# A mixed decoder layer: the first up unit's weight splits moved between the output stage's residuals, two statistics placed later, early loads and one split reordered

### What does this kernel compute?

```python
def _mem_kv(mem, g_mem, w_mem_kv):                      # memory stages (mk, mv)
    kv = (_rmsnorm(mem, g_mem) @ w_mem_kv).reshape(B, mem.shape[1], 2, MX_HEADS, MX_DH)
    return kv[:, :, 0], kv[:, :, 1]

def _layer(x, ...):
    h = _rmsnorm(x, g_attn)
    z = h @ w_in                                        # s, qk, v, u, gates, ...
    ...                                                 # three branches, gated and summed
    x = x + merged @ w_out                              # output stage
    a, b = jnp.split(_rmsnorm(x, g_ffn) @ w_up, 2, axis=-1)   # up units
    x = x + (jax.nn.silu(a) * b) @ w_down               # down
    return x, ...
# then a last _rmsnorm. D_MODEL 1024, D_FF 2816, 512 prompt + 64 sample rows = 576 columns, 256 memory rows
```

### Which lines change?

The first up unit's sums go one after the other without waiting for the output stage's panels, the third and fourth into buffers that are free then (`cp`, `rms_b`). Its pair load comes two panels earlier. Its high and low splits are issued one at a time, the low ones between a tile's residual add and the wait for ScalarE's scaled tile. The second norm's column sums and broadcast stand after products 3 and 5 of that unit (before: 1 and 3), and VectorE's part of them inside the unit. The first norm's column sums and broadcast stand after panels 0 and 2 of mv (before: at the end of mk and after panel 1 of mv), the broadcast in another bank. At the start, weight panels 2 and 3 are loaded between the loads of x. The split of down's second panel is issued after four more g tiles.

```diff
@@ -298,6 +298,8 @@
         def pair_s(j, i):
+            if isinstance(i, int) and i == QK and j >= 3:
+                return cp[:, :, :].rearrange("p a n -> p (a n)")[:, 0:KW] if j == 3 else rms_b[:, 0:KW]
             return w_sum[:, j - 3, :] if j >= 3 else (w_sum_q if early_unit(i) else w_sum_b)[:, j, :]
@@ -585,10 +587,13 @@
             sp.dma_start(b_sel[:, :], bias_select).then_inc(sel_loaded, 16)
-            for c in range(4):
+            for c in range(2):
                 load_x(c, x_loaded[c])
+            for c in range(2):
+                load_w(2 + c, c, 0)
+                load_x(2 + c, x_loaded[2 + c])
             sp.dma_start(pages[:, :], page_table).then_inc(pages_loaded, 16)
-            stream(2, FIRST["s"] + 4, 0)
+            stream(4, FIRST["s"] + 4, 0)
@@ -702,10 +707,10 @@
                 load_x(c, x_loaded[c])
-            stream(FIRST["w_out"] + 2, FIRST["w_out"] + 6)
+            stream(FIRST["w_out"] + 2, FIRST["w_out"] + 4)
             sp.wait_ge(o_lo_done, 4 * KT)
             load_pair(QK, 1, STREAM_AT["up"])
-            stream(FIRST["w_out"] + 6, FIRST["down"])
+            stream(FIRST["w_out"] + 4, FIRST["down"])
             sp.wait_ge(w_lo_done, FIRST["down"])
@@ -750,7 +755,7 @@
                 if n_cols == T:
-                    nc.scalar.activation(rms_b[:, 0:SEQ], bank(5), ACT.Copy)
+                    nc.scalar.activation(rms_b[:, 0:SEQ], bank(7 if count == 1 else 5), ACT.Copy)
                     nc.scalar.activation(rms_b[:, SEQ:T], bank(6)[:, 0:NS], ACT.Copy).then_inc(rms_ready, 1)
@@ -823,7 +828,7 @@
                         x_hi_tile(k)
-                if n == 1:
+                if n == 2:
                     rms_out(1, T)
@@ -853,6 +858,8 @@
                     out = gate[:, c * HT:(c + 1) * HT] if early_unit(i) else cp[:, c, :]
+                if c == 0 and isinstance(i, int) and i == QK:
+                    act.wait_ge(pair_lo_done, NJ * QK + 4)
                 nc.scalar.activation(out, pair_bank(j, i, s), ACT.Copy, scale=scale).then_inc(pair_copied, 1)
@@ -1129,6 +1136,9 @@
                     split_hi(p + 2, u)
+                if n >= KT - 2:
+                    act.wait_ge(mm_done, p + 1)
+                    hi_of(n - 3, QK, 1)
                 act.wait_ge(acc_free[u], FIRST["w_out"] // 2 + n // 2 + 1)
@@ -1149,13 +1159,8 @@
                     resid_square(n, u, 2, tile)
-                if n == KT - 3:
-                    for j in (0, 1, 2):
-                        hi_of(j, QK, 1)
-                if n == KT - 2:
-                    act.wait_ge(mm_done, FIRST["down"] - 1)
-                    for j in (3, 4):
-                        hi_of(j, QK, 1)
+                if 2 <= n < 5:
+                    hi_of(n - 2, QK, 1)
             act.wait_ge(mm_done, FIRST["down"])
@@ -1185,9 +1190,6 @@
                     hi_of(6, i + 1, 1 - s)
-                else:
-                    act.wait_ge(pair_mm, NJ * i + 7)
-                    split_hi(FIRST["down"] + 1, 1)
@@ -1205,6 +1207,8 @@
             for k in range(G_LATE, FT):
+                if k == G_LATE + 4:
+                    split_hi(FIRST["down"] + 1, 1)
                 if k == 13:
@@ -1348,13 +1352,13 @@
                     lam_columns()
-                if n == 7:
-                    norm_stats(1, T)
             for n in range(KT):
...
                 split_lo(p + 2, u)
+                if n == 0:
+                    norm_stats(1, T)
                 if n == 2:
@@ -1694,6 +1698,10 @@
                 nc.vector.tensor_tensor(halves(x_tile), acc_t(u), halves(x_tile), ALU.add).then_inc(acc_free[u], 1)
+                if n >= 3:
+                    if n in (4, 5):
+                        dve.wait_ge(pair_sum, 4 * QK + n - 2)
+                    lo_of(n - 3, QK, 1)
                 dve.wait_ge(x_gained, n + 1)
@@ -1721,11 +1729,7 @@
                 add_square(n, u, 2)
-                if n >= KT - 3:
-                    if n < KT - 1:
-                        first_lows(QK, n - (KT - 3))
             first_lows(QK, 2)
-            norm_stats(2, T)
@@ -1744,6 +1748,8 @@
                 nc.vector.tensor_tensor(a[:, HT:T], square[:, 0:HT], pair_bank(3, i, s), ALU.add).then_inc(pair_out, 1)
+                if first:
+                    norm_stats(2, T)
                 if not last:
@@ -1768,9 +1774,7 @@
                 nc.vector.tensor_tensor(g_tile[:, 0:HT], gate[:, 0:HT], pair_bank(6, i, s), ALU.mult).then_inc(pair_out, 1)
-                if last:
-                    split_lo(FIRST["down"] + 1, 1)
-                else:
+                if not last:
                     lo_of(6, n, t)
@@ -1788,6 +1792,8 @@
             for k in range(G_LATE, FT):
+                if k == G_LATE + 4:
+                    split_lo(FIRST["down"] + 1, 1)
                 if k == 13:
@@ -1899,7 +1905,7 @@
                     wait(pool, pair_sum, 4 * i + j - 1)
-                    if j == 3:
+                    if j == 3 and panels_end:
                         pool.wait_ge(mm_done, panels_end - 1)
@@ -1987,7 +1993,7 @@
             pool.wait_ge(mm_done, FIRST["w_out"])
-            first_sums(QK, FIRST["down"])
+            first_sums(QK, 0)
@@ -2084,7 +2090,9 @@
                 elif n_cols == T:
-                    nc.tensor.matmul(bank(5), ones, flat[:, 0:SEQ], start=True, stop=True)
+                    if count == 1:
+                        pe.wait_ge(lam_ready, 1)
+                    nc.tensor.matmul(bank(7 if count == 1 else 5), ones, flat[:, 0:SEQ], start=True, stop=True)
                     last = nc.tensor.matmul(bank(6)[:, 0:NS], ones, flat[:, QT * P + P - NS:QT * P + P],
@@ -2134,22 +2142,23 @@
                     norm_bcast(0, MEM)
-                if n == 7:
-                    norm_stats(1, T)
             for n in range(KT):
...
                 panel(FIRST["mv"] + n, u, m_hi, m_lo, n=MEM, nc_=1)
+                if n == 0:
+                    norm_stats(1, T)
                 if n == 1:
+                    pe.wait_ge(stat_ready, 2)
+                if n == 2:
                     norm_bcast(1, T)
-                if n == 2:
-                    pe.wait_ge(rms_ready, 2)
                 if n:
...
                 pe.wait_ge(nat_done, KT - 1)
+            pe.wait_ge(rms_ready, 2)
             turning("s", h_hi, h_lo, KT, first_tile=h_tile, before_turn=last_mv)
@@ -2492,9 +2501,9 @@
                 product(j, QK, 1, first=True)
-                if j == 1:
+                if j == 3:
                     norm_stats(2, T)
-                if j == 3:
+                if j == 5:
                     norm_bcast(2, T)
```

### What did one profiled run look like?

How to read it: one execution, slowest core, us unless ns; L and a number is a source line. 1 busy time by engine, 2 the same in 40 slices (tenths; PEclk the granted TensorE clock), 3 DMA queues, 4 the chain that set the end, 5 groups by cost and what they waited for, 6 DMA issues and landing times.

```text
span 1335.9 us, 25775 instructions
## 1 busy us (share of the span) xinstructions
PE 1307.6 (98%) x9986; PEld 1237.1 (93%) x9986; DVE 726.6 (54%) x1271; ACT 546.5 (41%) x1062; POOL 127.2 (10%) x157
## 2 busy tenths in 40 slices
PE   8899999999999999999999999998999999999997
PEld 8889999999888888988988889997999999999997
DVE  6656785333566522322344333567888888863333
ACT  5443653113567722212322343255555555552220
POOL 3677000000010100000000000001000000000001
PEclk9999999999999999999999999998999999999998
DMA  6545223524122297857597122331222222122221
GB/s 233 167 151 189 96 95 112 160 93 148 58 90 75 90 294 240 268 191 254 198 332 289 42 64 81 115 128 63 96 94 93 93 90 94 60 89 93 81 94 71
DMA packets 82092, 179.16 MB, mean 134 GB/s; under 512 B 5869, under 2 KB 40941, under 8 KB 80982
## 3 DMA queue, kind: packets, MB, share of 16 engines
q1 hardware_dynamic: 77750, 158.31, 34.7%
q10 hardware_dynamic: 2496, 12.58, 2.7%
q0 software_dynamic: 1760, 7.08, 1.6%
HBM read 166.13 MB, written 14.18 MB: 135 GB/s over the span
## 4 chain that ended last, share of the span: by engine, by line
PE 62%; issue 31%; DVE 3%; POOL 2%; ACT 1%; DMA 1%; POOLq 0%; SPq 0%; ACTq 0%; DVEq 0%
PE acc L2012 42%; PE acc L2187 7%; PE ps L2267 2%; PE ps L2248 2%; PE ps L2324 1%; PE ps L2301 1%; PE ps L2432 1%; POOL ssum L1859 1%; PE ps L2448 1%; PE ps L2258 1%; PE ps L2399 1%; PE ps L2039 1%; PE ps L2209 1%; PE ps L2381 1%; DVE w_lo L1242 0%
## 5 line engine op out<-in xcount | busy, mean ns | idle before, releaser
L1242 DVE TENSOR_TENSOR w_lo<-w_raw,w_hi 128x1024 fp32r<-128x1024 f32 x128 | 160.9, 1257 | 298.5 <-ACT w_hi L733 298.0
L2012 PE MATMUL acc<-h_hi,w_hi 128*128 128x288 f32 x896 | 208.0, 314 | 2.5 <-POOL h_lo L1839 2.4
L733 ACT ACTIVATE w_hi<-w_raw 128x1024 fp32r<-128x1024 f32 x128 | 135.2, 1056 | 168.2 <-PE acc L2514 74.9
L2012 PE MATMUL acc<-h_lo,w_hi 128*128 128x288 f32 x896 | 193.0, 297 | 0.0
L2012 PE MATMUL acc<-h_hi,w_lo 128*128 128x288 f32 x896 | 192.8, 297 | 0.0
L2012 PEld LDWEIGHTS acc<-h_hi,w_hi 128*128 128x128 f32 x896 | 142.8, 190 | 13.8 <-issue 9.1
L2012 PEld LDWEIGHTS acc<-h_hi,w_lo 128*128 128x128 f32 x896 | 144.3, 189 | 0.0
L2012 PEld LDWEIGHTS acc<-h_lo,w_hi 128*128 128x128 f32 x896 | 144.2, 189 | 0.0
L2187 PE MATMUL acc<-xs_lo,w_hi 128*128 128x288 f32 x352 | 104.9, 298 | 0.0
L2187 PE MATMUL acc<-xs_hi,w_lo 128*128 128x288 f32 x352 | 104.8, 298 | 0.0
L2187 PE MATMUL acc<-xs_hi,w_hi 128*128 128x288 f32 x352 | 104.4, 297 | 0.0
(11 more groups left out here) (388 smaller groups left out, 2929.0 us busy)
## 6 DMA issues: line engine op xcount, KB each, us to landing
w_raw<-w_stream SPq DMA_DIRECT2D x158, 512.0 KB, 3.6
v_pg<-cache_v SPq DMA_DIRECT2D x32, 512.0 KB, 4.7
w_raw_b<-w_stream SPq DMA_DIRECT2D x22, 512.0 KB, 4.2
k_even<-cache_k SPq DMA_DIRECT2D x16, 512.0 KB, 7.1
k_odd<-cache_k SPq DMA_DIRECT2D x16, 512.0 KB, 6.7
km_pg<-mem_k ACTq DMA_DIRECT2D x6, 1024.0 KB, 6.4
vm_pg<-mem_v ACTq DMA_DIRECT2D x6, 1024.0 KB, 6.8
x_sb<-xT SPq DMA_DIRECT2D x8, 576.0 KB, 5.9
```

Source lines behind the costliest of these rows:

```text
L733: nc.scalar.activation(w_hi[:, u, :], w_raw[:, u, :], ACT.Copy).then_inc(w_hi_done, 1)
L1242: nc.vector.tensor_tensor(w_lo[:, u, :], w_raw[:, u, :], w_hi[:, u, :].bitcast(F32), ALU.subtract)\
L2012: last = nc.tensor.matmul(acc[a][:, c, 0:n], w[:, u, k * P:(k + 1) * P], x[:, k0 + k, c * n:(c + 1) * n], start=start and k == 0 and t == ...
```

### What were the times without the change?

| what | before |
|---|---|
| median time (3 runs) | 1335.94 us |
| profiled execution, own time | 1337.81 us |
| its span in the profile | 1335.9 us, mean granted TensorE clock 0.990 |
| TensorE busy | 1307.6 us (98%) |
| VectorE, ScalarE, GpSimd busy | 726.6 us (54%), 546.5 us (41%), 127.2 us (10%) |
| TensorE waits: w_lo in the memory and s stages | 4.0 us in all, 4 times, longest 1.8 |
| TensorE waits: column sums, output joint; memory joint | 2.8 us once (VectorE ssum); 2.3 us once (GpSimd ssum) |
| TensorE waits: x_sb add; xs_lo, output joint | 2.5 us once; 0.7 us once |
| TensorE waits: h_lo at the start of s | 2.4 us, 3 times, longest 1.8 |
| TensorE waits: g_lo at the start of down | 1.5 us once |
| 21 to 25 us: TensorE matmuls, granted clock | 23, at 0.57 |

### Did it help?

New time over old: 0.9968, so close to no change.

| what | before | after |
|---|---|---|
| median time (11 runs each) | 1335.94 us (1333.53 to 1337.67) | 1332.02 us (1328.24 to 1333.26) |
| ratio after to before | | 0.9968, 95% interval 0.9958 to 0.9977 |
| profiled execution: own time, span | 1337.81, 1335.9 us | 1332.45, 1330.6 us |
| mean granted TensorE clock | 0.990 | 0.993 |
| TensorE busy | 1307.6 us | 1303.5 us |

The change saves 3.9 us by the medians and 5.3 us in the two profiled spans, where 11.3 us were forecast. The profiled execution of the kernel before took 1337.81 us, 1.9 us above the median and more than any of the eleven runs; that of the changed kernel lies 0.4 us above its median.

A forecast was written before the change was run, and what follows sets the result against it. The prediction took TensorE, busy for 98% of the span, to bound the kernel. Gains of 6.5 us (output joint), 3.5 us (memory stages) and 1.3 us (down) summed to 11.3 us, giving 1324.6 us, range 1319.5 to 1330.

The forecast's parts named there:

- The output joint: Where output panels meet the first up unit: about 9 us lost to waits and slow clock before, net gain 6.5 us.
- The third product: In the first up unit at the output joint: a remaining TensorE wait of about 0.7 us for the last differences.
- The clock at the joint: Before the change, 12 and 19 matmuls ran in two 5 us stretches, at 0.73 and 0.50; a full one holds some 38.
- The broadcast's wait: After product 5 at the output joint: TensorE waits some 2 us, as VectorE makes the diagonal later, after GpSimd's power.
- The memory stages: Waits of 1.78 and 2.34 us, each with a slow stretch, 6.5 us in all; 3.5 us counted as gain.
- Down: Start of down: TensorE's wait for g_lo, 1.5 us on the page, gives 1.3 us.
- The way to the other side: Output panels: GpSimd sums and added splits slow VectorE, broadcast's wait drops the clock; about 1339 us; slower by over 0.2%: 0.02.

### Why was the prediction wrong?

The direction was right, faster. The size was not: 11.3 us were forecast, 3.9 us came (1335.94 to 1332.02 us), outside the range of 1319.5 to 1330 us. The main cause of what was gained: at the output joint, where the last w_out panels hand over to the first up unit, the residual adds no longer stand behind weight splits, and TensorE waits for neither norm's column sums. The output joint with down's reordered split, without the new start, gave 2.7 us. The new start alone gave 1.6 us, with an interval that just reaches no change. The main cause of what was missed: both places had a second queue behind the one that was mended. At the joint it was ScalarE's, which kept TensorE waiting 3.43 us; in the memory stages it was VectorE's.

- **The output joint, "net gain: 6.5 us".** This is the step that failed most. It came from a loss of about 9 us less waits of 0.7 and 2 us that were to remain (that makes 6.3 us). The residual add's wait fell as forecast (2.48 to 0.50 us), and the column sums' wait of 2.76 us vanished. But the trace gave 4.1 us in the joint, less 0.8 us lost in the output panels ahead of it.
- **The third product "still waits about 0.7 us for the last differences".** It waited 3.43 us. The prediction looked at VectorE's chain alone, and forgot that the product's accumulator bank is freed by ScalarE's copy of the first product, which stood behind a square and two splits. Before the change that copy was hidden under the column sums' wait. With the copies moved ahead this wait was gone, but the fifth product then waited 1.89 us for another copy; the kernel took 1331.29 us, 0.7 us less by the medians and no less by the ratios.
- **The clock at the joint.** The prediction counted its fall before the change as lost time and let nothing of it remain in the 6.5 us. In the changed kernel 19 of the joint's matmuls still start about 0.23 us apart instead of 0.13 us, 1.9 us in all. And the loss before was read from one execution: with the start alone changed, the same joint took 23.4 us instead of 25.0 us. Against that trace the change gives 2.5 us there, not 4.1 us.
- **The broadcast's wait, "some 2 us".** It did not come: the diagonal was ready at 930.53 us and the broadcast ran at 931.10 us. The 3.43 us lost earlier in the unit had let VectorE catch up.
- **The memory stages, "3.5 us".** It was 2.6 us in the trace, and not for the reason given, that GpSimd's chain of sums would be as long as before: that chain cost no wait. By the starts of the same matmuls, TensorE was 5.1 us ahead of the kernel before in mv and had given back half by the s stage, in waits of 1.96 and 1.07 us for low parts. VectorE's queue held the wait for GpSimd's power (1.29 us idle) and the diagonal (2.54 us) in front of a low split, and with it the next weight load. With the diagonal one panel later the lead at s was 6.1 us instead of 2.6 us (1.4 us of the difference were there at 52 us, ahead of the edit), and the kernel took 1327.38 us, 8.0 us below the kernel before. Five of its six executions took 1328.46 us or less, one of the changed kernel's eleven did; the intervals of the two ratios overlap a little (0.993 to 0.9964, 0.9958 to 0.9977). Of the orders tried, this one cost the change most.
- **Down, "1.3 us".** It was 0.7 us: the wait for g_lo fell from 1.5 to 0.5 us, in two pieces instead of one.
- **The way to the other side.** The prediction named as its strongest rival that the earlier GpSimd sums would slow VectorE and make TensorE wait in the output panels. It happened in part, and had no price in the sum. GpSimd's four sums in a row lengthened VectorE's operations by 3.7 us, and TensorE lost 0.8 to 1.3 us in the output panels in all five traces that had the sums behind the changed order, in a row or in pairs, and nothing without them (1328.63 us with the sums left out). The page "SBUF — State Buffer" of the Trainium skill, section "Who interferes with whom", says that a VectorE instruction with two SBUF inputs contends with a GpSimd instruction that reads SBUF, and not with one that only writes it. The traces agree on both halves: 0.46 us became 1.47 us beside a sum, and stayed 0.46 us beside a memset.

What stays open: the two profiled executions differ by 5.3 us, the medians by 3.9 us; the traced execution of the kernel before was 1.9 us above its median, so the trace flatters the change. In the changed kernel's trace 0.6 us of lead are lost inside the memory attention, which no experiment but the start part alone (0.4 us) repeats, and 0.5 us behind the last matmul. None was followed.

### What carries over to other kernels?

When a wait at a joint is taken away, list every semaphore that the next instruction waits for, the one that frees its accumulator bank included, and read when each was signalled: waits that ended a little before the longest one are the new floor. In a short in-order queue, an operation that waits for a slow helper engine belongs behind the split that lets the next load start. Price work that is moved to an "idle" engine in the time of the engine it slows. Spreading it doesn't help where that engine has hardly any idle time. And read the price of a clock fall from more than one execution before it goes into a sum.

### What did the runs show of the hardware that was not expected?

- A GpSimd addition of two 128x512 tiles (1.3 to 1.4 us) makes a VectorE operation with two SBUF inputs last about 1 us longer (0.46 to 1.47 us, 0.45 to 1.54 us, 0.75 to 1.84 us); a GpSimd memset of the same tile (0.53 us) doesn't.
- The granted clock is not set by the length of one wait. With waits of 0.50 and 3.43 us at the output joint it fell to 0.79 and 0.86 in two windows of 5 us. With one wait of 2.95 us it stayed at 1.00, and all 40 matmuls of the next window ran. With waits of 0.51 and 1.89 us, 6 us of matmuls between them, it fell to 0.71 in a window. In the first case 19 of the joint's matmuls start about 0.23 us apart instead of 0.13 us, 1.9 us in all; in the second 4 do. The price in clock of the waits at this joint is therefore a range of 0 to about 2 us here, not a number.
- The same code at the same place can be granted a different clock. With the start order of the kernel before, the clock at 21 to 25 us was 0.57 in one trace and 1.00 in another; with its output joint, the joint took 25.0 and 23.4 us.
